# Gates of tiles 1 to 3 scattered into zeroed DRAM tables by GpSimd instead of spread by one-hot matmuls

## The chip, the cores and the metric

The kernel runs on one core of a Trainium2 chip. The metric is the device time of one execution in microseconds; the time shown is the median of three runs.

## The reference

Two layers of a decoder trunk over 512 tokens of 1024 channels, in float32. In each layer a token mixer (gated linear attention beside sliding-window attention) is followed by the PEER expert mixer, which is what the change touches:

```python
s = jnp.einsum('bthpd,pnd->bthpn', q, subkeys)          # 8 heads, 2 sides, 128 sub-keys
s_top, i_top = lax.top_k(s, 16)
cand = s_top[..., 0, :, None] + s_top[..., 1, None, :]   # 256 candidates
best, pos = lax.top_k(cand.reshape(B, T, 8, 256), 16)
experts = take_along_axis(i_top[0] * 128 + i_top[1], pos)
gates = jax.nn.softmax(best, axis=-1)
a = jnp.einsum('td,tkd->tk', hx, u[e])                   # 16384 experts
y = jnp.einsum('tk,tkd->td', g * jax.nn.gelu(a), v[e])
```

So each token picks 8 x 16 = 128 of 16384 experts, with a gate each; an expert that two heads of a token pick counts with the sum of both gates.

## The kernel before

The tokens lie in four tiles of 128. All weights come from one DRAM stream in units of 128x1024 floats (512 KB). Every product is done in three matmuls on rounded upper and lower parts (`hi`, `lo`): ScalarE rounds a unit (`w_hi`, L598), and GpSimd (POOL, L1007) or VectorE (L1867) makes the lower part `w_lo` by a subtraction. `raw` holds four units, `w_hi` and `w_lo` two each, so a unit can be split only after the one two places ahead of it is used.

Each layer ends with the expert mixer. Its **up stretch** has 128 units of expert weights `u`: 24 matmuls of 128x512 (L1057 to L1059) give one unit's activations of all 512 tokens, ScalarE does the GeLU (`gel`, L923) and stores them in DRAM (`expert_act`). Its **sums** have 128 units of `v`: for tiles 1 to 3 the dense product of gate and activation of all 16384 experts is the one operand of 18 matmuls a unit (L1075 to L1077); for that SP loads pairs of activations (`a_in`, L554) and of gates (`g_in`, L556) and VectorE multiplies them (L1982). Tile 0 goes another way in both kernels: POOL gathers the 128 activations (L1012) and the 128 rows of `v` (L1020) of each token by indirect DMAs, and VectorE adds them (L2004).

The dense gates of tiles 1 to 3 are made during the up stretch. VectorE ranks the candidates of all heads (`experts_of`, L1841 on), finds each pick's expert number for one tile at a time (`pick_tile`, L1876 to L1916), and from unit 32 on builds one-hot rows of 4 tokens at a time (L1937, L1938, L1944). TensorE multiplies them between the units (L1432, 96 groups of 4 matmuls a layer), ScalarE and VectorE copy the product into `gatebuf`, and ScalarE stores it in DRAM six times a layer. POOL splits units 0 to 31, VectorE units 32 on.

Every engine runs its instructions in program order, and waits are by semaphores: `hi_ready` (unit rounded), `lo_ready` (unit split), `unit_used`, `gate_stored`, `gel_stored`, `w_ready` (gates times activations split). SP issues all loads from one queue in program order: 96 of the 256 copies of `v` rows into `expert_down` go between the loads of the up stretch, and at its end stand these lines, of which the later ones wait for the earlier ones:

```python
load_split(l, U_U + 124, 0)
for half in range(2):
    sp.wait_ge(gate_stored[half], 16 + (l + 1) * DT * 16)
for b in range(4):
    load_pair(b, b)
for n in range(125, NK):
    load_split(l, U_U + n, n % RAW)
```

Of the kernel before, what the change touches and what calls it, by code (L numbers as in the profile page):

```python
# [22 lines left out]
ALU = mybir.AluOpType  # L23
# [18 lines left out]
GT = 64  # L42
# [5 lines left out]
HOT = 4  # L48
# [117 lines left out]
def groups_before(e):  # L166

    return e * 32 * DT // HOT_UNITS
# [32 lines left out]
def trunk(nc, stream, x_in, c_in, cols_in, rows_in, w2_in, sub_in, rel_in, onehot_in, mask_in, const_in,  # L201
# [4 lines left out]
    gate_d = nc.dram_tensor("expert_gate", (DSEQ // GT, P, NK, GT), F32, kind="Internal").ap()  # L206
# [79 lines left out]
    picked = at("picked", Z + 73, [P, 3, PICKS])  # L286
# [6 lines left out]
    topf_0 = at("topf_0", Z + 100, [P, 16, TOPK])  # L293
    best_0 = at("best_0", Z + 101, [P, PH, TOPK])
    posi_0 = at("posi_0", Z + 101.5, [P, PH, TOPK], U32)
    match_0 = at("match_0", Z + 0, [P, PICKS, TOPK])
    half_i0 = at("half_i0", Z + 8, [P, PICKS], U32)
    half_f0 = at("half_f0", Z + 8.5, [P, PICKS])
    picked_0 = at("picked_0", Z + 9, [P, 2, PICKS])
    gden_0 = at("gden_0", Z + 10, [P, 16])  # L300
    e_id = at("e_id", Z + 10.5, [P, PICKS])
    same_i = at("same_i", Z + 108, [P, 2, 4, P])
    idxT = at("idxT", Z + 100, [P, TT, 4, P])
    hot_j = at("hot_j", Z + 0, [P, HOT, 4, P], F32R)
    hot_i = at("hot_i", Z + 8, [P, HOT, 4, 2, P], F32R)
# [15 lines left out]
    g_in = at("g_in", Z + 72, [P, 4, DSEQ // GT, 2, GT])  # L321
# [13 lines left out]
    with ExitStack() as ctx:  # L335
        ps = ctx.enter_context(nc.psum_tensor("ps", [P, 8, 512], F32))

        def sem(name):
# [39 lines left out]
        out_ready, out_stored, down_lo, gate_upper = sem("out_ready"), sem("out_stored"), sem("down_lo"), sem("gate_upper")  # L378
        tile_done, row_tile = sem("tile_done"), sem("row_tile")
        x_half, half_sq, xn_act = sem("x_half"), sem("half_sq"), sem("xn_act")  # L380
        index_ready, down_stored, same_ready, row_added = (sem("index_ready"), sem("down_stored"), sem("same_ready"),
                                                         sem("row_added"))
# [50 lines left out]
        def _(sp):  # L433
# [26 lines left out]

            def load_listed(l, first, last):

                for p in range(first, last):
# [10 lines left out]
                    for n in range(copies_by(l, p - 1) if p else 0, copies_by(l, p)):  # L474
                        copy_down(l, n)

# [19 lines left out]
            for half in range(2):  # L496
                sp.sem_inc(gate_stored[half], 16)
            for l in range(DEPTH):
# [53 lines left out]
                def load_pair(pair, b):  # L552
# [3 lines left out]
                    sp.dma_start(g_in[:, b].rearrange("p c i t -> p c (i t)"),  # L556
                                 gate_d[:, :, src].rearrange("c j i t -> j c (i t)")).then_inc(ag_loaded[b], 16)
# [7 lines left out]
                for half in range(2):  # L565
                    sp.wait_ge(gate_stored[half], 16 + (l + 1) * DT * 16)
# [27 lines left out]
        def _(act):  # L594
# [180 lines left out]
            for l in range(DEPTH):  # L775
# [154 lines left out]
                with act.Fori(0, PICK0 // 4) as i:  # L930
                    experts(i, 4, 0)
                def gate_exp(tt):
                    def extra(b):
                        if b == 1:
                            act.wait_ge(gexp_in, l * TT + (tt or TT))
                            picks = best[:, tt] if tt else best_0[:]
                            act.activation(picks, picks, ACT.Exp).then_inc(gexp, 1)
# [1195 lines left out]
```

## Time and profile before

| | us |
|---|---|
| median of three runs (lowest to highest) | 3918.76 (3918.26 to 3919.43) |
| profiled execution: span | 3916.3 |
| TensorE busy | 3864.7 (99%) |
| VectorE busy | 2781.5 (71%) |
| ScalarE busy | 1523.5 (39%) |
| GpSimd busy | 1321.6 (34%) |

The span runs from the first to the last instruction of one profiled execution; the timed runs are 2.5 us longer than it. No other time of that execution is given. The engines in the profile are PE (TensorE matmul), PEld (its weight load), DVE (VectorE), ACT (ScalarE), POOL (GpSimd) and SP (the queue of loads). In a timeline, the bracket behind an instruction is the idle time of its engine before it, and what ended that. PEclk is the clock that TensorE was granted, as a share of full speed.

### The profile page before, as it was taken

The page shows a single profiled execution, that of the slowest core. Times are in us where ns is not written, and L with a number is a line of the kernel's source. Part 1 is how long each engine was busy: PE and PEld are TensorE (multiplying, and loading weights), DVE is VectorE, ACT ScalarE, POOL GpSimd, SP SyncE. Part 2 cuts the span into 40 slices and gives each one's busy share as a digit, 9 for nine tenths or more (in the row PEclk, how much of TensorE's full clock was granted, in tenths as well). Part 3 has the DMA queues.
Part 4 walks back from the last instruction along what each step waited for, and adds up shares of the span by engine and source line. Part 5 has one row for each costly group of instructions (what it writes and reads, how often), then busy time and mean ns, then how long its engine had stood idle before and what let it go on. Part 6 is the DMA issues. An engine that isn't in the chain of part 4 may idle for free.

```text
span 3916.3 us, 48823 instructions
## 1 busy us (share of the span) xinstructions
PE 3864.7 (99%) x18074; PEld 3129.0 (80%) x18074; DVE 2781.5 (71%) x4585; ACT 1523.5 (39%) x2251; POOL 1321.6 (34%) x758
## 2 busy tenths in 40 slices
PE   7999999999999999999999999999999999999999
PEld 5767878888888888888877678788888888888887
DVE  5736557987777758888776363589787776588886
ACT  4537433343333333333344373433433333433332
POOL 2432333440000017777334223334300000387772
PEclk9999999999999999999999999999999999999999
DMA  7635333667776579999746432237677765899995
GB/s 286 226 124 170 113 128 108 226 228 263 266 260 222 204 260 391 364 359 358 269 162 222 134 130 81 82 118 242 232 260 262 258 241 180 305 376 372 353 354 198
DMA packets 411869, 918.97 MB, mean 235 GB/s; under 512 B 38416, under 2 KB 176528, under 8 KB 410032
## 3 DMA queue, kind: packets, MB, share of 16 engines
q1 hardware_dynamic: 327664, 664.77, 49.2%
q0 software_dynamic: 45056, 134.38, 9.2%
q10 hardware_dynamic: 38976, 117.66, 7.8%
q8 instruction: 89, 1.46, 0.2%
q14 instruction: 84, 0.69, 0.1%
HBM read 794.00 MB, written 256.90 MB: 268 GB/s over the span
## 4 chain that ended last, share of the span: by engine, by line
PE 83%; issue 7%; DVE 4%; POOL 4%; ACT 1%; DMA 1%; ACTq 0%; POOLq 0%; SPq 0%; DVEq 0%
PE ps L1057 14%; PE ps L1058 14%; PE ps L1059 14%; PE ps L1075 10%; PE ps L1077 10%; PE ps L1076 10%; POOL w_lo L1007 4%; PE ps L1432 2%; PE ps L1333 1%; PE ps L1337 1%; PE ps L1335 1%; PE ps L1300 1%; PE ps L1314 1%; PE ps L1290 1%; PE ps L1251 1%
## 5 line engine op out<-in xcount | busy, mean ns | idle before, releaser
L598 ACT ACTIVATE w_hi<-raw 128x1024 fp32r<-128x1024 f32 x504 | 534.3, 1060 | 1595.1 <-PE ps L1059 1316.1
L1057 PE MATMUL ps<-h_hi,w_hi 128*128 128x512 f32 x2768 | 1086.5, 393 | 5.1 <-POOL w_lo L1007 3.5
L1058 PE MATMUL ps<-h_hi,w_lo 128*128 128x512 f32 x2768 | 1080.1, 390 | 0.0
L1059 PE MATMUL ps<-h_lo,w_hi 128*128 128x512 f32 x2768 | 1079.5, 390 | 0.0
L1007 POOL TENSOR_TENSOR w_lo<-raw,w_hi 128x1024 fp32r<-128x1024 f32 x242 | 614.4, 2539 | 1101.1 <-ACT w_hi L598 1101.1
L1012 POOL DMA_INDIRECT acts<-expert_act,e_act x256 | 381.6, 1491 | 1244.9 <-DMA expert_act<-gel 1167.5
L1057 PEld LDWEIGHTS ps<-h_hi,w_hi 128*128 128x128 f32 x2768 | 519.2, 188 | 122.4 <-issue 8.9
L1059 PEld LDWEIGHTS ps<-h_lo,w_hi 128*128 128x128 f32 x2768 | 518.5, 187 | 112.2
L1058 PEld LDWEIGHTS ps<-h_hi,w_lo 128*128 128x128 f32 x2768 | 518.8, 187 | 100.9
L1867 DVE TENSOR_TENSOR w_lo<-raw,w_hi 128x1024 fp32r<-128x1024 f32 x192 | 235.1, 1224 | 277.1 <-ACT w_hi L598 277.1
L1020 POOL DMA_INDIRECT down<-expert_down,e_row x256 | 325.3, 1271 | 210.6 <-DVE y L2004 87.8
L1076 PE MATMUL ps<-w_lo,g_hi 128*128 128x512 f32 x768 | 303.0, 395 | 0.0
L1075 PE MATMUL ps<-w_hi_more,g_hi 128*128 128x512 f32 x768 | 303.0, 395 | 0.0
L1077 PE MATMUL ps<-w_hi,g_lo 128*128 128x512 f32 x768 | 303.0, 395 | 0.0
L1076 PE MATMUL ps<-w_lo_more,g_hi 128*128 128x512 f32 x768 | 303.0, 395 | 0.0
L1075 PE MATMUL ps<-w_hi,g_hi 128*128 128x512 f32 x768 | 303.0, 395 | 0.0
L1077 PE MATMUL ps<-w_hi_more,g_lo 128*128 128x512 f32 x768 | 303.0, 395 | 0.0
L1944 DVE TENSOR_TENSOR hot_i<-same_i,idxT 128x1024 fp32r<-128x1024 f32 x192 | 234.2, 1220 | 0.0
L1076 PEld LDWEIGHTS ps<-w_lo,g_hi 128*128 128x128 f32 x768 | 144.7, 188 | 33.8
L1076 PEld LDWEIGHTS ps<-w_lo_more,g_hi 128*128 128x128 f32 x768 | 144.7, 188 | 33.8
L1075 PEld LDWEIGHTS ps<-w_hi_more,g_hi 128*128 128x128 f32 x768 | 144.7, 188 | 33.8
L1077 PEld LDWEIGHTS ps<-w_hi,g_lo 128*128 128x128 f32 x768 | 144.7, 188 | 33.8
(288 smaller groups left out, 6070.2 us busy)
## 6 DMA issues: line engine op xcount, KB each, us to landing
raw<-in_stream_dram SPq DMA_DIRECT2D x648, 512.0 KB, 3.5
expert_down<-in_stream_dram SPq DMA_DIRECT2D x256, 512.0 KB, 5.2
expert_act<-gel ACTq DMA_DIRECT2D x256, 256.0 KB, 2.1
raw_more<-in_stream_dram SPq DMA_DIRECT2D x128, 512.0 KB
expert_gate<-gatebuf ACTq DMA_DIRECT2D x12, 4096.0 KB, 12.9
a_in<-expert_act SPq DMA_DIRECT2D x128, 384.0 KB
g_in<-expert_gate SPq DMA_DIRECT2D x128, 384.0 KB
ada_first<-in_stream_dram SPq DMA_DIRECT2D x8, 1024.0 KB, 17.9
```

Of the source, the lines that this page charges most:

```text
L598: return act.activation(o, i, ACT.Copy)
L1007: pool.tensor_tensor(w_lo[:, s, :], raw[:, b, :], w_hi[:, s, :].bitcast(F32), ALU.subtract).then_inc(lo_ready, 1)
L1012: pool.indirect_dma_start(out=acts0[:, k:k + 1], out_offset=None, in_=act_d, in_offset=bass.IndirectOffsetOnAxis(ap=e_act[:, k:k + 1], axis=0)
L1020: pool.indirect_dma_start(out=down[k % VB][:], out_offset=None, in_=down_d[l], in_offset=bass.IndirectOffsetOnAxis(ap=e_row[:, k:k + 1], a ...
L1057: pe.matmul(o, w_hi[:, s, w], mov_hi[:, c, :], start=c == 0, stop=False)
L1058: pe.matmul(o, w_lo[:, s, w], mov_hi[:, c, :], start=False, stop=False)
L1059: mm = pe.matmul(o, w_hi[:, s, w], mov_lo[:, c, :], start=False, stop=c == KC - 1)
L1075: pe.matmul(o, sta_hi[:, 2 * q + kk, t], hi[:, w], start=first, stop=False)
L1076: pe.matmul(o, sta_hi[:, 2 * q + kk, t], lo[:, w], start=False, stop=False)
L1077: mm = pe.matmul(o, sta_lo[:, 2 * q + kk, t], hi[:, w], start=False, stop=last)
L1867: tt_op(w_lo[:, lowered % 2, :], raw[:, lowered % RAW, :], w_hi[:, lowered % 2, :].bitcast(F32), ALU.subtract).then_inc(lo_ready, 1)
L1944: tt_op(hot_i[:, n % HOT], same_i[:, n % 2].unsqueeze(2).to_broadcast([P, 4, 2, P]), both_parts.unsqueeze(3).to_broadcast([P, 4, 2, P]), A ...
```

## The change

The gates are no longer multiplied out. Each layer has a DRAM table of 16384 x 384 floats (`gate_d`, 25.2 MB). SP fills it with zeros in 48 copies from a small table of zeros in DRAM (`clear_gates`), queued between the weight loads from the unit `U_SQ` on. In the up stretch VectorE works in four rounds of two heads, all tiles at once: candidates, expert numbers (`choose`), normalised gates (`weigh`), then `merge` for each head: it compares the head's 16 picks with all picks of earlier heads of the same token, and adds the gates of equal ones, so that a later write holds the sum. The exponentials of the four rounds stand on ScalarE behind units 7, 18, 31 and 46 (`EXP_AT`). POOL writes each pick's gate with an indirect DMA of 128 words (`put_gate`), 384 per layer (8 heads, 3 tiles, 16 picks); one head's puts of a tile wait for those of the head before. POOL splits units 0 to 51 (`LOW0`), with two puts behind each split from unit 12 (`SCATTER0`) on; VectorE splits the units from 52 on. The gathers of tile 0 are as before, and start behind the last put. `g_in` is loaded from the table in the layout of `a_in`.

```diff
-HOT_UNITS = 80
+LOW0 = 52
+SCATTER0 = 12
+EXP_AT = (7, 18, 31, 46)
+CLEARS = 48
...
+            def clear_gates(l, n):
+                rows = gate_d[l].rearrange("(n p r f) o -> n p r (f o)", n=CLEARS, p=P, f=512)
+                sp.dma_start(rows[n], zero_d.unsqueeze(1).to_broadcast([P, NK * P * DSEQ // (CLEARS * P * 512), 512])
+                             ).then_inc(gate_cleared, 16)
...
-                    sp.dma_start(g_in[:, b].rearrange("p c i t -> p c (i t)"),
-                                 gate_d[:, :, src].rearrange("c j i t -> j c (i t)")).then_inc(ag_loaded[b], 16)
+                    sp.dma_start(g_in[:, b], gate_units[l][src].rearrange("i j t -> j i t")).then_inc(ag_loaded[b], 16)
...
-                for half in range(2):
-                    sp.wait_ge(gate_stored[half], 16 + (l + 1) * DT * 16)
+                for tt in range(DT):
+                    sp.wait_ge(gate_put[tt], (l + 1) * PICKS * 16)
...
+            def put_gate(l, n):
+                h, tt, c = n // (DT * TOPK), n // TOPK % DT, n % TOPK
+                if tt == 0 and c == 0:
+                    pool.wait_ge(picked_ready, l * PH + h + 1)
+                if c == 0 and h:
+                    pool.wait_ge(gate_put[tt], 16 * (l * PICKS + h * TOPK))
+                pool.indirect_dma_start(out=gate_d[l],
+                                        out_offset=bass.IndirectOffsetOnAxis(ap=gate_i[:, tt, h, c:c + 1], axis=0),
+                                        in_=gate_v[:, tt, h, c:c + 1], in_offset=None
+                                        ).then_inc(gate_put[tt], 16)
...
-                pool.wait_ge(index_ready, l + 1)
+                pool.wait_ge(gate_cleared, (l + 1) * CLEARS * 16)
+                lowered = SCATTER0
+                for n in range(DT * PICKS):
+                    if n % 2 == 0 and lowered < LOW0:
+                        split(l * N_SPLIT + U_U + lowered, lowered % RAW)
+                        lowered += 1
+                    put_gate(l, n)
...
-                                for q in range(4):
-                                    o = ps[:, 4 + n % 2 * 2 + q // 2, q % 2 * 256:q % 2 * 256 + 256]
-                                    mm = pe.matmul(o, hot_j[:, n % HOT, q, :],
-                                                   hot_i[:, n % HOT, q].rearrange("p a b -> p (a b)"),
-                                                   start=True, stop=True)
...
+                def merge(h):
+                    own, n = gate_v[:, :, h, :], h * TOPK
...
+                    both = [P, DT, TOPK, n]
+                    hit = same[:, :DT * TOPK * n].rearrange("p (t k m) -> p t k m", t=DT, k=TOPK)
...
+                    step(tt_op(hit, mine, earlier, ALU.is_equal))
+                    step(tt_op(hit, hit, weights, ALU.mult))
+                    step(dve.tensor_reduce(own, hit, AX_X, ALU.add))
+                    tt_op(own, own, gate_r[:, :, h, :], ALU.add).then_inc(picked_ready, 1)
...
+                for g in range(4):
+                    experts_of(2 * g)
+                    experts_of(2 * g + 1)
+                    choose(g)
+                    weigh(g)
+                    merge(2 * g)
+                    merge(2 * g + 1)
+                while lowered < 124:
+                    lower_next()
```

What POOL does in the up stretch, before: the last splits of its loop, then the gathers of tile 0 (`acts`, `down`).

```order
L1007 TENSOR_TENSOR w_lo<-raw,w_hi 128x1024 [waits hi_ready]
L1031 REGISTER_ALU
L1031 COMPARE_AND_BRANCH
L1012 DMA acts_144<-expert_act,e_act 128x1 [waits gate_stored1,gel_stored0,gate_stored0,gel_stored1,down_stored,index_ready]
L1012 DMA acts_144<-expert_act,e_act 128x1 x15
L1020 DMA down_157<-expert_down,e_row 128x1024
```

And POOL there now: the first split behind the loop and its puts (`expert_gate`), the last split, and the last puts ahead of the gathers.

```order
L975 TENSOR_TENSOR w_lo<-raw,w_hi 128x1024 [waits hi_ready,gate_cleared]
L991 DMA expert_gate<-gate_v,gate_i 6291456x1 [waits picked_ready]
L991 DMA expert_gate<-gate_v,gate_i 6291456x1
L975 TENSOR_TENSOR w_lo<-raw,w_hi 128x1024 [waits hi_ready]
L991 DMA expert_gate<-gate_v,gate_i 6291456x1 x2
...
L991 DMA expert_gate<-gate_v,gate_i 6291456x1 [waits gate_put2]
L991 DMA expert_gate<-gate_v,gate_i 6291456x1 x15
L980 DMA acts_133<-expert_act,e_act 128x1 [waits gel_stored1,gel_stored0,down_stored]
L980 DMA acts_133<-expert_act,e_act 128x1 x15
```

Between its splits POOL now issues two puts, behind the last split 304 more, and the gathers come behind all of them.

SP at the end of the up stretch of layer 0, now (`a_in`, `g_in`: the first loads for the sums; `raw`: units 125 to 127, then the first units of the sums):

```order
L427 DMA raw<-in_stream_dram 128x1024 [waits lo_ready] x29
L556 DMA a_in<-expert_act 128x2x384 [waits gel_stored0,gate_put2,gel_stored1,gate_put1,gate_put0]
L558 DMA g_in<-expert_gate 128x2x384
...
L427 DMA raw<-in_stream_dram 128x1024 [waits lo_ready] x3
L443 DMA raw<-in_stream_dram 128x1024 [waits lo_ready] x4
```

The order is that of before; the wait ahead of the first `a_in` was for two semaphores `gate_stored`, and is now for the three of the puts.

VectorE in the third round, now: the wait for the exponentials, then merge 4 (`same` holds the comparisons):

```order
L1843 TENSOR_REDUCE gden<-best 128x8 [waits gexp,dve_step]
L1844 RECIPROCAL gden<-gden 128x8 [waits dve_step]
L1846 TENSOR_TENSOR gate_132<-best,gden 128x32 [waits dve_step]
L1847 TENSOR_TENSOR gate_r<-best,gden 128x3x32
L1860 TENSOR_TENSOR same<-gate_f 128x3072 [waits dve_step]
L1861 TENSOR_TENSOR same<-same,gate_r 128x3072 [waits dve_step]
L1862 TENSOR_REDUCE gate_v<-same 128x3x16 [waits dve_step]
L1863 TENSOR_TENSOR gate_v<-gate_v,gate_r 128x3x16 [waits dve_step]
```

Merge h works on 768h elements a partition, 768 in the first and 5376 in the last; before, VectorE had the one-hot rows in this place.

## Rows read from the trace of the kernel before

**Rows 1.** The page: span, busy time and its share by engine.

```profile
span 3916.3 us, 48823 instructions
...
PE 3864.7 (99%) x18074; PEld 3129.0 (80%) x18074; DVE 2781.5 (71%) x4585; ACT 1523.5 (39%) x2251; POOL 1321.6 (34%) x758
```

**Rows 2.** Timeline of PE, both up-stretches' ends: start us, us, engine, line.

```profile
696.21 0.44 PE L1057 MATMUL ps<-h_hi,w_hi 128*128 128x512 f32 x1
...
1394.62 0.39 PE L1057 MATMUL ps<-h_hi,w_hi 128*128 128x512 f32 x1
...
1395.30 0.39 PE L1057 MATMUL ps<-h_hi,w_hi 128*128 128x512 f32 x1
...
1440.19 0.40 PE L1075 MATMUL ps<-w_hi,g_hi 128*128 128x512 f32 x1
...
2632.56 0.44 PE L1057 MATMUL ps<-h_hi,w_hi 128*128 128x512 f32 x1
...
3375.62 0.40 PE L1075 MATMUL ps<-w_hi,g_hi 128*128 128x512 f32 x1
```

**Rows 3.** Layer 0's stretch, tile hot_i alone: us, busy (x) of PE, PEld, DVE.

```profile
696.20:1440.40 744.20, 58.91 (x384) 56.91 (x384) 117.12 (x96) 1.00 0.67 238
```

**Rows 4.** Timeline of POOL, indirect gathers (in brackets: idle before).

```profile
1450.21 0.94 POOL L1012 DMA_INDIRECT acts<-expert_act,e_act  x1 [0.30 <-issue]
...
1472.50 1.70 POOL L1012 DMA_INDIRECT acts<-expert_act,e_act  x1 [0.30 <-issue]
```

**Rows 5.** Timeline of DVE, what ran beside the last gather.

```profile
1472.43 0.95 DVE L1987 TENSOR_TENSOR g_lo<-a_in,g_hi 128x768 fp32r<-128x768 f32 x1
```

**Rows 6.** Timelines of POOL and DVE, splits beside the picks of layer 0.

```profile
823.65 2.39 POOL L1007 TENSOR_TENSOR w_lo<-raw,w_hi 128x1024 fp32r<-128x1024 f32 x1 [3.06 <-ACT w_hi L598]
829.46 4.19 POOL L1007 TENSOR_TENSOR w_lo<-raw,w_hi 128x1024 fp32r<-128x1024 f32 x1 [3.42 <-ACT w_hi L598]
834.90 3.91 POOL L1007 TENSOR_TENSOR w_lo<-raw,w_hi 128x1024 fp32r<-128x1024 f32 x1 [1.25 <-ACT w_hi L598]
...
829.09 2.29 DVE L1893 TENSOR_TENSOR match<-match,topf 128x2048 f32<-128x2048 f32 x1
...
836.58 4.37 DVE L1893 TENSOR_TENSOR match<-match,topf 128x2048 f32<-128x2048 f32 x1
```

**Rows 7.** Lines of DVE: op, tiles, shapes xcount | busy us, mean ns.

```profile
L1867 DVE TENSOR_TENSOR w_lo<-raw,w_hi 128x1024 fp32r<-128x1024 f32 x192 | 235.1, 1224 | 277.1 <-ACT w_hi L598 277.1
...
L1888 DVE TENSOR_TENSOR match<-const,half_f 128x2048 f32<-128x2048 f32 x16 | 36.7, 2293 | 0.6
...
L1897 DVE TENSOR_REDUCE picked<-match 128x128 f32<-128x2048 f32 x16 | 36.5, 2284 | 0.4
```

**Rows 8.** Timelines of DVE and ACT: candidates, their end, split, lower part.

```profile
702.71 3.63 DVE L1841 TENSOR_TENSOR cand<-top 128x256 f32<-128x256 f32 x4
...
791.63 1.53 DVE L1919 COPY topf<-topf 128x256 f32<-128x256 f32 x1
...
1424.14 1.06 ACT L598 ACTIVATE w_hi<-raw 128x1024 fp32r<-128x1024 f32 x1 [3.89 <-PE ps L1059]
...
1425.24 1.23 DVE L1867 TENSOR_TENSOR w_lo<-raw,w_hi 128x1024 fp32r<-128x1024 f32 x1 [4.21 <-ACT w_hi L598]
```

**Rows 9.** Timeline of SP, layer 0: first loads for the sums.

```profile
1394.35 0.38 SPq L554 DMA_DIRECT2D a_in<-expert_act  x1
...
1402.24 8.26 SPq L435 DMA_DIRECT2D raw<-in_stream_dram  x3
```

**Rows 10.** The page: DMA issues by tiles, with median us to landing.

```profile
raw<-in_stream_dram SPq DMA_DIRECT2D x648, 512.0 KB, 3.5
...
expert_act<-gel ACTq DMA_DIRECT2D x256, 256.0 KB, 2.1
```

**Rows 11.** Stretches: us, busy (x) by engine, PEclk, DMA share, GB/s.

```profile
250.00:560.00 310.00, 309.41 (x1658) 238.47 (x1657) 171.87 (x323) 151.76 (x311) 101.78 (x42) 1.00 0.41 137
...
1955.00:1990.00 35.00, 30.83 (x140) 25.14 (x139) 30.48 (x35) 20.41 (x37) 4.80 (x2) 0.90 0.15 51
```

More of the change, by code:

```diff
@@ L47 @@
 SPLITS = 4
-HOT = 4
 ROW0 = 9
@@ L163, in row_unit_of, with clears_by @@
     return ROW0 + k * (NK - 1 - ROW0) // PICKS
-def groups_before(e):
-    return e * 32 * DT // HOT_UNITS
+def clears_by(l, p):
+    first, last = PLACE[l]["w", U_SQ] - START[l], PLACE[l]["w", U_U - 8] - START[l]
+    return CLEARS * min(max(p - first + 1, 0), last - first) // (last - first)
 def pairs_lowered_at(n):
@@ L205, in trunk @@
     act_units = act_d.rearrange("(i j t) o -> i j (t o)", i=NK, j=P)
-    gate_d = nc.dram_tensor("expert_gate", (DSEQ // GT, P, NK, GT), F32, kind="Internal").ap()
+    gate_d = [nc.dram_tensor(f"expert_gate{l}", (NK * P * DSEQ, 1), F32, kind="Internal").ap() for l in range(DEPTH)]
+    gate_units = [g.rearrange("(i j t) o -> i j (t o)", i=NK, j=P) for g in gate_d]
+    zero_d = nc.dram_tensor("zeros", (P, 512), F32, kind="Internal").ap()
     down_d = [nc.dram_tensor(f"expert_down{l}", (NK * P, D), F32, kind="Internal").ap() for l in range(DEPTH)]
@@ L475, in load_listed @@
                         copy_down(l, n)
+                    for n in range(clears_by(l, p - 1) if p else 0, clears_by(l, p)):
+                        if l == 0 and n == 0:
+                            sp.wait_ge(zeros_stored, 16)
+                        clear_gates(l, n)
             sp.dma_start(silu_first[:], c_in).then_inc(c_loaded, 16)
@@ L495, in _ @@
                 load_first(c)
-            for half in range(2):
-                sp.sem_inc(gate_stored[half], 16)
+            sp.wait_ge(zeros_made, 1)
+            sp.dma_start(zero_d, zeros[:]).then_inc(zeros_stored, 16)
             for l in range(DEPTH):
@@ L973, in _ @@
-                for e0 in range(0, HOT_UNITS + 4, 4):
-                    experts(0, 4, HOT0 + e0, gates_after(e0))
+                experts(0, 4, 0)
+                for e0 in range(4, 52, 4):
+                    experts(0, 4, e0, gate_exp(e0))
+                with act.Fori(13, 31) as i:
+                    experts(i, 4, 0)
                 def pair_hi(j):
@@ L979, in pair_hi @@
                     copy(g_hi[:, j // 4 % 2, j % 4 * 2:j % 4 * 2 + 2, :], a_in[:, j % 4]).then_inc(w_hi_ready, 1)
-                for e0 in range(HOT0 + HOT_UNITS + 4, 124, 4):
-                    experts(0, 4, e0, gate_exp(0) if e0 == 120 else None)
                 experts(0, 4, 124, pair_hi)
```

277 lines of the change are left out of this document (81 added, 196 removed).

## The prediction, made before the run

> **What bounds the kernel now.** I read the page first [rows 1]: TensorE is busy 99% of a span of 3916.3 us, so a change saves what it takes off TensorE and costs what makes TensorE wait. The three timed runs have a median of 3918.76 us, 2.5 us above the profiled span; the sum below is made on the span and carried over to the median.
>
> The change lies in the up projection of the experts, once per layer. The timeline of PE [rows 2] bounds it: unit 1 starts at 696.21 us, the first matmul of the sums at 1440.19, and in layer 1 at 2632.56 and 3375.62. Three matmuls start 0.68 us apart where nothing lies between them, so one unit of 24 takes 5.44 us. The 127 units after unit 0 would need 690.9 us and take 744.0 and 743.1. The difference, 53.1 and 52.2 us, is the one-hot matmuls (384 per layer [rows 3]), the transposes ahead of them and their short waits.
>
> Three more views tell what the new work will meet. The timeline of POOL tells that an indirect DMA of 128 single words holds POOL for 0.94 us, plus 0.30 of idle, and 1.70 us in another place [rows 4]; there VectorE ran an instruction with two SBUF inputs from 1472.43 to 1473.38 [rows 5], and the DMA ended 0.82 us after that. So a put waits for the rest of such an instruction. Next, POOL's splits of 2.39 us [rows 6]: beside a two-input instruction of VectorE that was already running one takes 4.19, its own 2.3 after that one's end; and one of VectorE (2.29) takes 4.37 when a split (834.90) has the turn. Whoever runs first holds the other up. Last, the timeline of SP [rows 9]: the first loads for the sums are issued at 1394.35, and the weights of unit 125 stand behind eight of them, at 1402.24.
>
> **The change part by part, for one layer; times are those of layer 0.**
>
> *Removed from TensorE:* 53.1 and 52.2 us, 105.3 in both layers. Left alone, the stretch would end at 696.2 + 690.9 = 1387.1 instead of 1440.2. VectorE loses its one-hot work, ScalarE its copies and stores of gates; neither is on the path.
>
> *ScalarE's new waits:* it now waits for VectorE ahead of the exponentials behind units 7, 18, 31 and 46, with its next split and GeLU queued behind. VectorE took from 702.71 to 791.63 for the candidates of eight heads [rows 8], 11.1 us each, so it is ready for the first at 725, ahead of unit 7's end at 696.2 + 7 x 5.44 = 734; each later round leaves 10 to 20 us. I take 0.
>
> *Tables of zeros:* 48 copies of 0.5 MB per layer are queued on SP between weight loads, and read and write DRAM. In the stretches that take them the DMA engines are busy 41% of the time in layer 0 [rows 11]. One copy more per load of the same size leaves them under full, and each load is issued four units ahead. I take 0; if this cover were gone, a copy of 0.5 MB at the 137 GB/s of that row would hold a load for 4 us.
>
> *POOL, units 12 to 51.* POOL must split one unit per 5.44 us, as before, but now issues two puts with each: 2.39 + 2 x (0.94 + 0.30) = 4.87 us. The slack is 0.57 us a unit, 23 us over the 40 units. No trace shows a scatter; the nearest row is the gather of 128 words, whose instruction handles as many words, and I take its 0.94. VectorE now works beside this. Three of its four rounds fall here, each with four blocks of two inputs of about 2.3 us (compares of 128x2048, 2.29 [rows 7], and products of the same size), and the seven merges, with two such instructions each. From 2.29 us for 2048 elements and 1.22 for 1024 [rows 7] an instruction costs 0.15 us + 1.04 ns an element; merge h has 768h elements, so 0.15 + 0.80h us, and the 14 sum to 47 us. POOL loses what its running instruction doesn't cover; I take 0.8 us of each block as covered: 12 x 1.5 = 18, and 47 - 14 x 0.8 = 36. That is 54 us lost; 23 are slack, and 31 make TensorE wait, because POOL splits only two units ahead. The bounds are 0 (it all fits between) and 54.
>
> *VectorE's own lateness, inside those 31 us.* ScalarE does the last exponentials behind unit 46, which ends at 696.2 + 46 x 5.44 = 946.5, so at about 950. Merges 6 and 7 with their reductions (2.28 us for 2048 elements [rows 7], the same rate) need 3 x 4.95 + 3 x 5.75 + 2 = 34 us: 984. VectorE takes over the lower parts at unit 52, due to start at 973.7. So 11 us are lost here even if POOL meets no collision; the two delays overlap, so I count the larger.
>
> *POOL, the other 304 puts.* Split 51 and its two puts would be done at 962.8 (unit 49 done) + 1.2 + 2.4 + 2.5 = 969; with the 31 us, at 1000. From there POOL only puts. VectorE lowers one unit per 5.44 us (1.22 us, two inputs [rows 7]); a put that starts in it loses about 0.5 on average. (5.44 - 0.5) / 1.24 = 4 puts a unit, 1.36 us each, 413 us: the last is issued at 1413 and lands about 2.1 us later (the nearest row, a store [rows 10]): 1415.
>
> *What waits for the last put.* SP's first loads for the sums now wait for it, 21 us later than the 1394.35 of before, and queued behind them are the weights of units 125 to 127. So: 1415 + 7.9 for the eight loads [rows 9] + 3.5 to landing [rows 10] + 1.06 on ScalarE + 1.23 on VectorE [rows 8] and 0.3 between them = 1429: unit 125. TensorE should have come there at 1387.1 + 31 - 16.3 = 1402, so it stands idle for 27 us. Units 125 to 127 take 16.3: the sums start at 1445.5, 5 us later than before. TensorE's clock adds to it: between the layers, around a 4-us pause, the granted clock of 35 us is 0.90 [rows 11], the rest at 1.00 and some at half (1.2 GHz): 3.5 us lost. I take that once a layer: 9 us later in all.
>
> POOL's gathers for the sums start with the sums, as they did, and the loop over the sums keeps its loads. Sum: 2 x 9 = 18 us on the span, 3934; on the median **3937 us**. So the 105 us taken off TensorE are spent on waiting for POOL.
>
> *A rule against the row.* In rows 4 and 5 a gather waits for a tensor_tensor of VectorE. The Trainium skill ("SBUF — State Buffer", Who interferes with whom) says that a VectorE instruction with two SBUF inputs holds up only GpSimd instructions that read SBUF, and infers that descriptor generation, needing the write interface, is not stalled by tensor_tensor. By that rule the puts would run at 1.24 us throughout, which makes the time of the first rival below, against 3937 by the rows. The trace disagrees for indirect DMAs: 1.70 us against 0.94.
>
> **The rivals.**
>
> *Faster: the puts slip between.* Places: units 12 to 51 and the gate at unit 125. If puts pay nothing for VectorE, 80 of them cost only slack and the other 304 take 304 x 1.24 = 377 us: 969 + 11 + 377 = 1357, ahead of the 1394 that SP reaches anyway; only VectorE's 11 us stay. The sums start at 1398, 42 us earlier: 3918.8 - 84 = **3835 us**. For it: many gathers took 0.94 beside busy VectorE. Against it: the row of 1.70. The Trainium skill's rule named above speaks for it. The sign turns where the last put lands: at 1415 + (1440.2 - 1449) = 1406 it is no change, 9 us earlier than my sum.
>
> *Slower still: a scatter costs more than a gather.* Where a put takes 1.1 instead of 0.94, four and the lost 0.5 no longer fit in one unit: 1.40 + 0.13 each, 304 x 1.53 = 465 us, 52 more, and 80 x 0.16 = 13 more ahead of that: 65 us a layer, 3937 + 130 = **4067 us**. For it: no scatter is in the trace. Against: the same 128 words and indices.
>
> *The zeros are late or hold up loads:* 4 us at a few loads; some 20 us, within the forecast's own range.
>
> **How the numbers follow.** The forecast has a chance of 0.55, the first rival 0.31, the second 0.13. The forecast's own range is 3900 to 3985: between 13 and 47 us lost in units 12 to 51 move the last put by about 18 us either way, 36 in two layers, and a second slow-clock stretch per layer adds 7. The range of all takes in the first rival's 3835 and, since larger prices of a scatter are less likely, the second's up to 4065. A measurement here can tell about 0.2% (8 us) from no change; the forecast's range crosses that band in its lower part, with 0.10 in it and 0.04 below. So faster 0.35, same 0.10, slower 0.55.
>
> **What would show it.** In the profile after: no matmul on hot_i; the stretch with pauses of TensorE between units 20 and 51 behind POOL's splits, some 30 us; POOL busy without a break from unit 12 on, puts of 0.94 and longer ones beside VectorE's merges; four puts a unit after unit 52; the last put near 1413 us; one idle time of TensorE of 20 to 30 us before unit 125; the sums at 1440 to 1455. I am wrong if the last put lands before 1394, if unobstructed puts take clearly other than 0.94 us, or if TensorE waits for weights ahead of the up projection.

## The result, and the profile after

The change makes the kernel slower by 0.7%: 3945.6 us (median of 4 runs, 3944.0 to 3946.6) against 3918.5 before on the same chip, a ratio of 1.0068 with a 95% interval of 1.0054 to 1.0083. The prediction was 3937 us, slower, with a range of 3835 to 4065.

The page of the changed kernel, the lines that answer to [rows 1], then the head of the chain of waits and the group of the puts (busy us, mean ns):

```profile
span 3944.0 us, 47278 instructions
...
PE 3794.1 (96%) x17288; PEld 3052.4 (77%) x17288; DVE 2387.7 (61%) x3882; ACT 1398.6 (35%) x2029; POOL 2292.1 (58%) x1566
...
PE 63%; POOL 24%; issue 6%; DVE 4%; ACT 2%; DMA 1%; SPq 0%; ACTq 0%; POOLq 0%; DVEq 0%
...
L991 POOL DMA_INDIRECT expert_gate<-gate_v,gate_i x768 | 870.0, 1133 | 222.5 <-issue 221.7
```

TensorE is busy 70.6 us less, and the span is 27.7 us longer: TensorE now waits, and 24% of the chain that ended last runs over POOL. The timeline of PE in the up stretches shows where; it answers to [rows 2] (unit 1, unit 12, unit 52, unit 125 and the first matmul of the sums, layer 0; then unit 1, 12, 52, 125 and the sums of layer 1; in brackets the idle time before and its releaser):

```profile
700.30 0.44 PE L1041 MATMUL ps<-h_hi,w_hi 128*128 128x512 f32 x1
...
760.23 0.39 PE L1041 MATMUL ps<-h_hi,w_hi 128*128 128x512 f32 x1
...
1012.94 0.39 PE L1041 MATMUL ps<-h_hi,w_hi 128*128 128x512 f32 x1
...
1436.35 0.79 PE L1041 MATMUL ps<-h_hi,w_hi 128*128 128x512 f32 x1 [26.13 <-DVE w_lo L1874]
...
1454.75 0.40 PE L1059 MATMUL ps<-w_hi,g_hi 128*128 128x512 f32 x1
...
2647.20 0.44 PE L1041 MATMUL ps<-h_hi,w_hi 128*128 128x512 f32 x1
...
2707.12 0.39 PE L1041 MATMUL ps<-h_hi,w_hi 128*128 128x512 f32 x1
...
2961.84 0.39 PE L1041 MATMUL ps<-h_hi,w_hi 128*128 128x512 f32 x1
...
3385.61 0.79 PE L1041 MATMUL ps<-h_hi,w_hi 128*128 128x512 f32 x1 [26.49 <-DVE w_lo L1874]
...
3403.94 0.40 PE L1059 MATMUL ps<-w_hi,g_hi 128*128 128x512 f32 x1
```

Units 1 to 12 run at 5.45 us each, undisturbed. The 40 units from 12 to 52 would take 217.7 us and take 252.7 and 254.7: 35.0 and 37.0 us are lost there. These losses are what the text calls the pauses. Units 52 to 124 run at 5.44 again, then come 26.1 and 26.5 us of idle time ahead of unit 125. Against [rows 2] the sums start 14.6 us later in layer 0 and 28.3 in layer 1, which is the whole loss.

**The pauses** are not all waiting. The windows of units 12 to 52 of layer 0 and of 4.85 us behind one stop, then the timeline of PE at the last two stops:

```profile
760.23:1012.94 252.71, 229.68 (x961) 185.84 (x960) 215.30 (x308) 70.77 (x89) 224.66 (x124) 0.95 0.63 212
985.06:989.91 4.85, 4.85 (x11) 3.79 (x12) 4.82 (x3) 0.00 (x0) 4.34 (x3) 0.50 0.65 216
```

```profile
985.06 0.79 PE L1041 MATMUL ps<-h_hi,w_hi 128*128 128x512 f32 x1 [5.76 <-POOL w_lo L975]
...
1004.62 0.79 PE L1041 MATMUL ps<-h_hi,w_hi 128*128 128x512 f32 x1 [6.05 <-POOL w_lo L975]
```

TensorE is idle for 23.0 of the 35.0 us, 21.5 of them in five stops of 2.6 to 6.1 us behind POOL's splits. For the other 12.0 us it is busy and slow: behind four of the five stops its granted clock is 0.50 (1.2 GHz) for some 3 to 6 us and its matmuls start 0.43 us apart instead of 0.23, which adds up to 9.4 us; the rest is small delays. In layer 1 the idle time is 23.0 us as well, and the time at the lower clock costs 11.5.

Why POOL's splits are late is seen in the timelines of POOL and DVE around unit 50 of layer 0 (L991 a put, L975 a split; L1860 and L1861 the compare and the product of a merge, L1862 its reduction):

```profile
973.53 5.03 POOL L991 DMA_INDIRECT expert_gate<-gate_v,gate_i  x1 [0.30 <-issue]
978.58 6.35 POOL L975 TENSOR_TENSOR w_lo<-raw,w_hi 128x1024 fp32r<-128x1024 f32 x1
...
989.91 6.44 POOL L991 DMA_INDIRECT expert_gate<-gate_v,gate_i  x1 [0.17 <-issue]
996.65 5.46 POOL L991 DMA_INDIRECT expert_gate<-gate_v,gate_i  x1 [0.30 <-issue]
1002.14 2.36 POOL L975 TENSOR_TENSOR w_lo<-raw,w_hi 128x1024 fp32r<-128x1024 f32 x1
...
972.77 4.96 DVE L1860 TENSOR_TENSOR same<-gate_f 128x4608 f32<-128x4608 f32 x1
977.77 4.96 DVE L1861 TENSOR_TENSOR same<-same,gate_r 128x4608 f32<-128x4608 f32 x1
...
989.75 5.74 DVE L1860 TENSOR_TENSOR same<-gate_f 128x5376 f32<-128x5376 f32 x1
995.52 5.76 DVE L1861 TENSOR_TENSOR same<-same,gate_r 128x5376 f32<-128x5376 f32 x1
1001.32 5.75 DVE L1862 TENSOR_REDUCE gate_v<-same 128x48 f32<-128x5376 f32 x1
```

The first put starts 0.76 us after a compare and ends 0.83 us after the compare's end (972.77 + 4.96 = 977.73, 978.56); the split behind it waits in the same way for the product. The next two puts wait out the last merge. Each block of VectorE with two SBUF inputs costs POOL one instruction's wait: 4.1, 4.0, 5.5 and 4.5 us over 0.96 and 2.39. The reduction of 5.75 us, with one input, costs nothing: the split inside it takes 2.36.

**After unit 52** the same shows on a small scale. Timelines of POOL and DVE (L1874 is VectorE's lower part):

```profile
1042.51 1.13 POOL L991 DMA_INDIRECT expert_gate<-gate_v,gate_i  x1 [0.31 <-issue]
...
1047.73 1.28 POOL L991 DMA_INDIRECT expert_gate<-gate_v,gate_i  x1 [0.30 <-issue]
...
1418.14 0.96 POOL L991 DMA_INDIRECT expert_gate<-gate_v,gate_i  x1 [0.30 <-issue]
...
1041.58 1.23 DVE L1874 TENSOR_TENSOR w_lo<-raw,w_hi 128x1024 fp32r<-128x1024 f32 x1 [4.00 <-ACT w_hi L599]
1046.96 1.22 DVE L1874 TENSOR_TENSOR w_lo<-raw,w_hi 128x1024 fp32r<-128x1024 f32 x1 [4.16 <-ACT w_hi L599]
```

A put that overlaps a lower part ends 0.83 us after it (1042.81 and 1043.64; 1048.18 and 1049.01). Four puts fill a unit, 1.356 us each over 304 puts, and the last of 384 ends at 1419.1.

**What waits for it**, in the timelines of SP (answering to [rows 9]) and DVE:

```profile
1420.39 0.38 SPq L556 DMA_DIRECT2D a_in<-expert_act  x1
...
1425.00 0.96 DVE L1896 TENSOR_TENSOR a_in<-a_in,g_in 128x768 f32<-128x768 f32 x1 [23.16 <-DMA g_in<-expert_gate]
...
1435.00 1.23 DVE L1874 TENSOR_TENSOR w_lo<-raw,w_hi 128x1024 fp32r<-128x1024 f32 x1 [1.57 <-ACT w_hi L599]
```

The row of the windows for the idle time (columns as in [rows 11]):

```profile
1410.00:1441.00 31.00, 4.87 (x13) 3.70 (x13) 7.23 (x7) 3.81 (x5) 6.96 (x8) 0.56 0.61 212
```

SP's first load for the sums goes out 26 us later than in [rows 9], 1.3 us behind the last put; the weights of unit 125 stand behind it, and their lower part is done at 1436.2. The granted clock of this stretch is 0.56, so most of it is at 1.2 GHz, and the restart with it: the first matmul of unit 125 takes 0.79 us instead of 0.39, and units 125 to 127 take 18.4 us instead of 16.3.

**A loss that the prediction had at nothing** lies ahead of the stretch. Unit 0 starts at 693.5 us, 4.1 later than before. The copies of zeros crowd the DMA engines: the windows (the DMA share is the last column but one) of the changed kernel, and of the kernel before:

```profile
480.00:500.00 20.00, 20.00 (x88) 16.33 (x88) 11.74 (x12) 5.22 (x6) 7.93 (x4) 1.00 0.93 341
```

```profile
480.00:500.00 20.00, 20.00 (x89) 16.33 (x88) 11.74 (x12) 5.12 (x6) 7.61 (x5) 1.00 0.53 177
```

ScalarE then waits for a weight load, and TensorE stops at 536.7 us for 3.3 us (timelines of ACT and PE), with the granted clock at 0.93 in the 20 us from 540:

```profile
536.44 1.06 ACT L599 ACTIVATE w_hi<-raw 128x1024 fp32r<-128x1024 f32 x1 [5.42 <-DMA raw<-in_stream_dram]
...
539.97 0.80 PE L1059 MATMUL ps<-w_hi,h_hi 128*128 128x512 f32 x1 [3.29 <-POOL w_lo L975]
```

In layer 1 nothing is lost ahead of the up stretch.

### The profile page after: what moved, and what is told of

It is laid out like the page before. It is cut to its first block, busy times and chain, and to the rows that moved or that the text cites. A ratio compares the mean times of both kernels' runs of the same rounds, so it can differ in the third digit from the quotient of the medians.

```text
span 3944.0 us, 47278 instructions
## 1 busy us (share of the span) xinstructions
PE 3794.1 (96%) x17288; PEld 3052.4 (77%) x17288; DVE 2387.7 (61%) x3882; ACT 1398.6 (35%) x2029; POOL 2292.1 (58%) x1566
## 4 chain that ended last, share of the span: by engine, by line
PE 63%; POOL 24%; issue 6%; DVE 4%; ACT 2%; DMA 1%; SPq 0%; ACTq 0%; POOLq 0%; DVEq 0%
POOL expert_gate L991 20%; PE ps L1059 10%; PE ps L1061 10%; PE ps L1060 10%; PE ps L1041 8%; PE ps L1043 8%; PE ps L1042 8%; POOL w_lo L975 4%; PE ps L1316 1%; PE ps L1320 1%; PE ps L1318 1%; PE ps L1283 1%; PE ps L1297 1%; DMA raw<-in_stream_dram 1%; ACT w_hi L599 1%
## 5 line engine op out<-in xcount | busy, mean ns | idle before, releaser
L975 POOL TENSOR_TENSOR w_lo<-raw,w_hi 128x1024 fp32r<-128x1024 f32 x282 | 721.3, 2558 | 1015.4 <-ACT w_hi L599 1014.1
L991 POOL DMA_INDIRECT expert_gate<-gate_v,gate_i x768 | 870.0, 1133 | 222.5 <-issue 221.7
L1874 DVE TENSOR_TENSOR w_lo<-raw,w_hi 128x1024 fp32r<-128x1024 f32 x152 | 186.2, 1225 | 627.1 <-ACT w_hi L599 627.1
L1000 POOL DMA_INDIRECT down<-expert_down,e_row x256 | 320.5, 1252 | 217.7 <-DVE y L1918 97.7
L1059 PEld LDWEIGHTS ps<-w_hi,g_hi 128*128 128x128 f32 x768 | 144.7, 188 | 33.8
```

The source lines that it names most:

```text
L975: pool.tensor_tensor(w_lo[:, s, :], raw[:, b, :], w_hi[:, s, :].bitcast(F32), ALU.subtract).then_inc(lo_ready, 1)
L991: pool.indirect_dma_start(out=gate_d[l], out_offset=bass.IndirectOffsetOnAxis(ap=gate_i[:, tt, h, c:c + 1], axis=0), in_=gate_v[:, tt, h, ...
L1000: pool.indirect_dma_start(out=down[k % VB][:], out_offset=None, in_=down_d[l], in_offset=bass.IndirectOffsetOnAxis(ap=e_row[:, k:k + 1], a ...
L1059: pe.matmul(o, sta_hi[:, 2 * q + kk, t], hi[:, w], start=first, stop=False)
L1874: tt_op(w_lo[:, lowered % 2, :], raw[:, lowered % RAW, :], w_hi[:, lowered % 2, :].bitcast(F32), ALU.subtract).then_inc(lo_ready, 1)
```

## The experiments

Theory: what comes off TensorE is paid back to POOL at two places, (a) pauses in units 12 to 51, because puts and splits wait out VectorE's instructions with two SBUF inputs (the slow restarts of TensorE are counted with them), and (b) idle time ahead of unit 125, because the last put is late and the weights stand behind it. The main rivals: the put has a rate of its own; VectorE is late by itself. Ratios are against the kernel before, with 95% intervals.

### 1. The sums' loads behind the last weights (on b)

```diff
-load_split(l, U_U + 124, 0)
+for n in range(124, NK): load_split(l, U_U + n, n % RAW)
+for n in range(RAW): load_down(l, n)
 for tt in range(DT): sp.wait_ge(gate_put[tt], (l + 1) * PICKS * 16)
...
-experts(0, 4, 124, pair_hi)              # ScalarE
+experts(0, 4, 124)
...
-lower_next()                             # VectorE
-for j in range(4): product(j)
+while lowered < NK: lower_next()
+split_down(0); split_down(1)
+for j in range(4): product(j)
```

> Only the order of the queues at the end of the up projection differs: SP loads the weights of units 125 to 127 and the first four down weights ahead of its wait for the puts, VectorE lowers these units ahead of the first products, ScalarE rounds the first products behind unit 127. My theory (part of the saved time is paid back because units 125 to 127 stand behind the wait for the last put): TensorE no longer idles 26 us ahead of unit 125; units 125 to 127 run from about 1410 to 1427 us; the last put stays at about 1419, the first product follows at about 1425, the sums start at about 1430 instead of 1455 (layer 0). About 24 us a layer: 3897 us (3890 to 3905). Rival (the sums themselves need the gates so late that it makes no difference, the idle time only moves to a place ahead of the sums): 20 us and more of idle ahead of the sums, 3940 to 3946 us.

Measured: 3915.1 us, ratio 0.9991 (0.9981 to 1.0001): the change's whole loss is gone, but only 30 of the 48 us came, and the time lies outside the theory's range. Unit 125 starts at 1410.7 without a gap; the sums start at 1436.8. The rows that say why (timelines of PE and ACT):

```profile
1436.77 0.80 PE L1060 MATMUL ps<-w_hi,g_hi 128*128 128x512 f32 x1 [9.56 <-DVE g_lo L1902]
...
1431.25 1.56 ACT L598 ACTIVATE g_hi<-a_in 128x768 fp32r<-128x768 f32 x2
```

The idle time of (b) was the queue order, as the theory says. But the new order has a wait of its own: ScalarE rounds the first products only behind unit 127 and two down weights, and VectorE makes no lower part of a product before the fourth product.

### 2. No merges (on a)

```diff
-if h == 0:
+if h < PH:
     dve.tensor_copy(own, gate_r[:, :, h, :]).then_inc(picked_ready, 1)
     return
```

> Left out: the summing of picks of equal experts over heads (each head's gates are written as they are). My theory (the pauses of TensorE in units 12 to 51, about 35 us a layer, come from VectorE's two-input instructions that hold up POOL's splits, the merges above all, and from VectorE being late at unit 52): the pauses fall below 10 us a layer, unit 52 starts some 28 us earlier, the last put and the end of unit 124 move earlier together, so the idle time of 26 us ahead of unit 125 stays. 2 x 28 us: 3889 us (3880 to 3905). Rival (the two puts with each split fill POOL by themselves, merges or not): the pauses stay at 30 us and more, 3935 to 3946 us.

Measured: 3881.8 us, ratio 0.9907 (0.9891 to 0.9924). Units 12 to 52 take 220.6 us in layer 0, so the pauses fall from 35.0 to 2.9. The idle time stays, as foreseen: the timeline of PE has it ahead of unit 125.

```profile
1405.52 0.79 PE L1041 MATMUL ps<-h_hi,w_hi 128*128 128x512 f32 x1 [27.75 <-DVE w_lo L1874]
```

### 3. A short lower part after unit 52 (on b, and on the put's own rate)

```diff
+part_w = slice(0, 16 if lowered < 124 else 1024)
-tt_op(w_lo[:, lowered % 2, :], raw[:, lowered % RAW, :], w_hi...
+tt_op(w_lo[:, lowered % 2, part_w], raw[:, lowered % RAW, part_w], w_hi...
```

> Left out: for units 52 to 123 VectorE computes only 16 of the 1024 columns of the lower part (an instruction of about 0.1 us in place of 1.22). My theory (a put cannot begin while VectorE runs an instruction with two SBUF inputs, so each unit's lower part takes 1.2 of 5.44 us away from POOL and four puts share the rest): puts after unit 52 come every 1.24 to 1.28 us instead of 1.356, the last of layer 0 ends at about 1393 instead of 1419, the idle time ahead of unit 125 is under 3 us; 2 x 25 us: 3895 us (3888 to 3905). Rival (1.356 us is the put's own rate, by the rule that such an instruction does not hold up descriptor generation): pitch 1.35 to 1.36, the last put at 1419, 3940 to 3946 us.

Measured: 3887.7 us, ratio 0.9923 (0.9906 to 0.9939), at the lower edge of the theory. The puts come every 1.262 us, the last of layer 0 ends at 1392.05, and there is no idle time ahead of unit 125. The put's own rate is 0.96 + 0.30 us; the other 0.09 was VectorE's.

### 4. The lower part from PSUM

```diff
+copy(ps[:, 4 + 2 * s:6 + 2 * s, :], raw[:, b, :])        # ScalarE, units 54 to 125
 copy(w_hi[:, s, :], raw[:, b, :]).then_inc(hi_ready, 1)
...
-tt_op(w_lo[...], raw[...], w_hi[...], ALU.subtract)      # VectorE
+tt_op(w_lo[...], ps[:, 4 + 2 * s:6 + 2 * s, :], w_hi[...], ALU.subtract)
```

> The whole computation. For units 54 to 125 ScalarE copies the raw weights to PSUM as well (1.06 us more of its time a unit), and VectorE computes the lower part from PSUM and SBUF instead of from two SBUF tiles. Theory A (it is the second SBUF input that locks POOL out): puts after unit 52 come every 1.24 to 1.30 us, the last of layer 0 by about 1400, idle ahead of unit 125 under 8 us, 3893 to 3912 us. Theory B (any instruction of VectorE of 1.2 us on SBUF holds a put up as long): pitch 1.35 to 1.36, last put 1419, 3940 to 3950 us. Rival (the put's own rate): as B; the run with the short lower part tells it from B.

Measured: 3889.5 us, ratio 0.9929 (0.9913 to 0.9946), a little below the numbers of theory A. The puts come every 1.264 us. VectorE's instruction is as long as before, and the put that starts inside it is not held up (timelines of POOL and DVE, and the last put):

```profile
1043.11 0.96 POOL L993 DMA_INDIRECT expert_gate<-gate_v,gate_i  x1 [0.30 <-issue]
...
1048.15 0.96 POOL L993 DMA_INDIRECT expert_gate<-gate_v,gate_i  x1 [0.30 <-issue]
...
1390.26 0.96 POOL L993 DMA_INDIRECT expert_gate<-gate_v,gate_i  x1 [0.30 <-issue]
...
1042.45 1.23 DVE L1878 TENSOR_TENSOR w_lo<-ps,w_hi 128x1024 fp32r<-128x1024 f32 x1 [4.28 <-ACT w_hi L599]
1047.83 1.22 DVE L1878 TENSOR_TENSOR w_lo<-ps,w_hi 128x1024 fp32r<-128x1024 f32 x1 [4.16 <-ACT w_hi L599]
```

So it is the second SBUF input that holds a put up. The Trainium skill ("SBUF — State Buffer", Who interferes with whom) says that an instruction of VectorE with at most one SBUF input, outside its two-port modes, does not contend with GpSimd; these rows agree. Which part of a put waits, its reading of indices and gates from SBUF or another, no run here separates.

### 5. The merges through PSUM as well (on a)

```diff
+step(dve.tensor_copy(ps[:, 2, 0:DT * TOPK], gate_f[:, :, h, :]))
+for tt in range(DT):
+    hit, mine = ps[:, 4:8, :]..., ps[:, 2, tt * TOPK:tt * TOPK + TOPK]...
     step(tt_op(hit, mine, earlier, ALU.is_equal))
     step(tt_op(hit, hit, weights, ALU.mult))
     step(dve.tensor_reduce(own[:, tt, :], hit, AX_X, ALU.add))
```

> The whole computation: the kernel with the lower parts from PSUM, and in it the merges too work through PSUM (a head's own indices are copied there, the compare and the product are made tile by tile in PSUM, so that neither has two SBUF inputs). My theory (the pauses in units 12 to 51 come from the merges' two SBUF inputs, which hold POOL's puts and splits up): the longest put falls from 6.4 to below 3 us, the pauses of TensorE from about 35 to about 12 us a layer; what stays is VectorE's lateness at unit 52, since its last two merges start only behind the exponentials of unit 46. 3889 - 2 x 22 = 3845 us (3832 to 3862). Rival (VectorE holds POOL up as long from PSUM, or the pauses come from VectorE's lateness alone): pauses of 30 us and more, 3880 to 3895 us.

Measured: 3855.3 us, ratio 0.9839 (0.9822 to 0.9855). The longest put falls from 6.44 to 2.40 us. The pauses are 17.1 us in layer 0 (about 12 were expected), and 14.0 of them are one gap (timelines of POOL, DVE and PE; L1865 is the merge's product, which the split inside it does not wait for):

```profile
966.23 2.38 POOL L977 TENSOR_TENSOR w_lo<-raw,w_hi 128x1024 fp32r<-128x1024 f32 x1 [0.64 <-ACT w_hi L599]
...
965.92 1.77 DVE L1865 TENSOR_TENSOR ps<-ps,gate_r 128x1536 f32<-128x1536 f32 x1
...
995.32 0.79 PE L1043 MATMUL ps<-h_hi,w_hi 128*128 128x512 f32 x1 [14.03 <-DVE w_lo L1880]
```

With POOL free, VectorE's lateness at unit 52 comes to light, behind the collisions that had covered it.

### 6. No puts at all

```diff
-sp.wait_ge(gate_put[tt], (l + 1) * PICKS * 16)
+sp.wait_ge(gate_cleared, (l + 1) * CLEARS * 16)
...
-put_gate(l, n)
```

> Left out: all 768 puts (the gates of tiles 1 to 3 stay zero); the zero copies, the merges and the loads that follow are made. My theory (pauses need the puts: a put that waits out a merge's instruction stands ahead of a split; alone, a split of 2.4 us has 3 us to spare in each unit): pauses under 15 us a layer in units 12 to 51, most of them VectorE's lateness at unit 52, no idle ahead of unit 125: 3918.8 - 105 + 4 + 2 x 10 = 3838 us (3825 to 3850). Rival (the merges hold the splits up by themselves): pauses of 30 us and more a layer, 3870 us and more.

Measured: 3852.9 us, ratio 0.9834 (0.9818 to 0.9851), 3 us above the range of the theory. The pauses are 16.4 us in layer 0, 10.5 of them one gap at unit 52, where VectorE is late. The splits that its blocks hold up without any put make TensorE wait 2.8 us in two stops; the rest, 3.1 us, is about what the run without merges keeps too (2.9). The time is only 2.4 us below the run before, which suggests that with the merges and lower parts through PSUM the 768 puts cost little; the two runs differ in more than the puts, and both wait for VectorE at unit 52.

### 7. Exponentials earlier (is VectorE's lateness part of the loss?)

```diff
-EXP_AT = (7, 18, 31, 46)
+EXP_AT = (7, 18, 30, 42)
```

> The changed kernel with one table changed: exponentials behind units 7, 18, 30 and 42 instead of 7, 18, 31 and 46, so VectorE begins its last two merges some 19 us earlier. Theory A (part of the 35 us of pauses is VectorE's lateness at unit 52, as the prediction counted 11 us): unit 52 of layer 0 starts 8 to 14 us earlier than 1013, the idle time ahead of unit 125 stays; 3945 - 2 x 11 = 3923 us (3915 to 3930). Theory B (the pauses are all the merges holding POOL up, whenever they run): unit 52 within 3 us of 1013, 3938 to 3946 us.

Measured: 3945.6 us, ratio 1.0067 (1.0052 to 1.0083): theory B. Units 12 to 52 take 253.1 us (762.0 to 1015.1) against 252.7, though VectorE now stands idle ahead of its first lower part (timeline of DVE):

```profile
1011.11 1.23 DVE L1874 TENSOR_TENSOR w_lo<-raw,w_hi 128x1024 fp32r<-128x1024 f32 x1 [20.31 <-ACT w_hi L599]
```

In the changed kernel the lateness lies wholly inside the pauses that the collisions make.

### 8. Zeros spread over more loads

```diff
-first, last = PLACE[l]["w", U_SQ] - START[l], ...
+first, last = PLACE[l]["w", U_V] - START[l], ...
```

> The changed kernel, with the 48 copies of zeros per layer spread over more loads (from the first value unit on instead of from the first query and key unit of the sliding attention). My theory (in layer 0 the copies crowd the DMA engines between 480 and 540 us, a weight load comes late, TensorE stops 2.6 us and runs at half clock for 3.4): no gap near 537 us, unit 0 of the up projection at 689 to 690 us instead of 693.5, the rest as before: about 3941 us. Rival (the copies cost a stop wherever they stand): a gap of 2 us and more remains somewhere ahead of unit 0, which starts at 693 us or later, 3944 to 3946 us.

Measured, in a single run: 3942.4 us. The DMA share of 480 to 500 us is 0.76 instead of 0.93, the gap near 537 us is 1.5 us instead of 3.3, and unit 0 starts at 690.5: 3.0 of the 4.1 us come back. The gap is shorter but not gone, so the result lies between theory and rival. The two last kernels below have the zeros in the same places and start unit 0 at 690.6 and 690.2; all kernels with the zeros as they came start it between 691.6 and 695.3. So where the copies stand matters. That it is their crowding which delays the load fits the shares, and is not shown apart from the place.

### 9. All together, and two repairs

First 5 with the order of 1 and the exponentials of 7:

> The whole computation: as the run before, with the queues at the end of the stretch in the order of the first experiment and the exponentials behind units 7, 18, 30 and 42 instead of 7, 18, 31 and 46. My theory: VectorE is no longer late at unit 52 (972 to 982 us), pauses under 6 us a layer, the last put by 1365, no idle time ahead of unit 125 or of the sums, which start at 1393 to 1402 us in layer 0: 3818 us (3808 to 3835). Rival (VectorE's work as a whole is too long for units 12 to 51, whenever the exponentials come): pauses stay at 10 us and more, 3840 us and more.

Measured: 3863.6 us, ratio 0.9858 (0.9842 to 0.9875), slower than experiment 5 and above the theory's range. Two gaps remain (timeline of PE, layer 0):

```profile
989.75 0.79 PE L1044 MATMUL ps<-h_hi,w_hi 128*128 128x512 f32 x1 [8.76 <-DVE w_lo L1881]
...
1412.84 0.79 PE L1062 MATMUL ps<-w_hi,g_hi 128*128 128x512 f32 x1 [7.06 <-DVE g_lo L1908]
```

VectorE has no idle time left before unit 52 and is still done only at 988 us: the rival. And the order of experiment 1, good where the put is the last to come, now makes the sums late: the loads for the sums stand behind four down weights that wait for the lower parts of units 124 to 127, and go out at 1397.9 with the last put done at 1360.4. So, next, POOL splits up to unit 55, the down weights go back behind the loads for the sums, and the zeros are spread as in 8:

```diff
-LOW0 = 52
+LOW0 = 56
...
-for n in range(RAW): load_down(l, n)     # ahead of the wait for the puts
```

> The whole computation: lower parts and merges through PSUM; exponentials behind units 7, 18, 30 and 42; POOL splits up to unit 55 and VectorE takes over at 56; the weights of units 125 to 127 are loaded ahead of the wait for the puts (the down weights stay behind it), and the products stand behind VectorE's work on unit 126; zeros spread as in the eighth run. My theory: VectorE is done with the merges at about 988 us and takes over at unit 56, due at about 998, so the pauses are under 5 us a layer; the last put at about 1373 us, with units 125 to 127 in front of it no idle time above 3 us; sums start at about 1396 in layer 0 (1410 in the run without these moves): 3825 us (3816 to 3838). Rival (pair loads and products behind a later last put cost as much as the pauses gave): idle ahead of the sums of 8 us and more, 3840 to 3856 us.

Measured (the tenth run of the next expectation): 3838.5 us, ratio 0.9795 (0.9782 to 0.9809), at the edge of both. Units 12 to 52 take 220.6 us, the last put ends at 1369.3, nothing waits ahead of unit 125. One gap remains (timeline of PE):

```profile
1397.54 0.76 PE L1062 MATMUL ps<-w_hi,g_hi 128*128 128x512 f32 x1 [6.06 <-DVE w_lo L1913]
```

ScalarE had the products from 1378.5 on and rounded the first at 1393.6, behind its work on unit 127. The last edit moves that:

```diff
-experts(0, 4, 124)
-for j in range(4): pair_hi(j)
+experts(0, 4, 124, lambda b: pair_hi(b - 1) if b else None)
+pair_hi(3)
```

> The whole computation: as the tenth run, but ScalarE rounds the first three products between its work on units 125, 126 and 127 instead of behind all of it. In the tenth run the products were ready at 1378.5 to 1385 and ScalarE rounded the first at 1393.6, TensorE idle from 1391.5 to 1397.5. My theory: this order alone holds the sums up, so the idle time falls below 1 us and the sums of layer 0 start at about 1392; 3838.5 - 2 x 5.5 = 3827 us (3822 to 3833). Rival (the down weights or the products' lower parts on VectorE are late as well): idle ahead of the sums of 4 us and more, 3835 to 3840 us.

Measured: **3821.2 us**, ratio 0.9750 (0.9737 to 0.9764), 2.5% faster than the kernel before, 3.2% faster than the change as it came, and 1 us below the theory's range. The page:

```profile
PE 3765.1 (99%) x17288; PEld 3034.0 (79%) x17288; DVE 2398.9 (63%) x3972; ACT 1527.3 (40%) x2165; POOL 2182.4 (57%) x1574
```

The timeline of PE, where the sums of layer 0 start:

```profile
1390.96 0.40 PE L1061 MATMUL ps<-w_hi,g_hi 128*128 128x512 f32 x1
```

The sums of layer 0 start 49.2 us earlier than in [rows 2], nearly all of the 53.1 that the one-hot matmuls took, and TensorE is busy 99% again. The gain between the medians was more than expected (17.4 us instead of 11). The traces differ by 14.4 us (spans 3833.0 and 3818.6): the sums start 6.6 us earlier in layer 0 and 13.5 in layer 1, of which 6.6 come from layer 0, 0.7 from between the layers and 6.2 from layer 1's own gap. The rest lies in the run before: the execution profiled there was its fastest, 3.5 us below its median.

## Why the prediction was right

The sign, the two places and the reason were those of the forecast; the median is 9 us above it. That it is so near is in part luck: in units 12 to 51 the idle time was counted 8 us a layer too long, and 12 to 14 us a layer of slow running were not counted.

- *One-hot work off TensorE*: 105.3 us in both layers, borne out by the last run: its sums start 49.2 us earlier in layer 0, with 2.9 us of pauses left in units 12 to 52.
- *POOL in units 12 to 51*: its loss was predicted at 54 us a layer, and 52.3 are measured (38.6 in the 80 puts over 0.96 us each, 13.7 in the 40 splits over 2.37). The price per block was right: the four waits of the last two merges, at 0.8 us covered, were to be 18.2 us and are 18.0. That the merges are what matters is shown by experiments 2 and 5. Of these 54 us, 23 were taken as slack and 31 as waiting; TensorE is idle for only 23.0 us in either layer, so more was absorbed than the slack of 23, and why was not followed up.
- *VectorE's own lateness*, said to be 11 us inside those 31: right. Moving it alone changes nothing (experiment 7), and it comes out once the collisions are gone (10.5 us in experiment 6, 14.0 in 5, 8.8 in 9).
- *The puts after unit 52*: 1.36 us each, measured 1.356; the last issued at 1413, measured 1418.1, behind the zeros' 4 us and pauses 4 us longer than counted. The nearest row, the gather's 0.94, held for the scatter: the undisturbed put takes 0.96.
- *The idle time ahead of unit 125*: 27 us, measured 26.1 and 26.5. Experiments 1, 3 and 4 show the cause from two sides, by the order and by the rate.
- *The clock*: the term that was sized worst. It was taken once a layer, at 3.5 us, for the long stop ahead of unit 125, and 3.5 more stood in the range. That stop costs 2.1 and 2.0 us in units 125 to 127, but the short stops in units 12 to 51 cost 9.4 us in layer 0 and 11.5 in layer 1. The busy time shows it too: TensorE is busy 70.6 us less than before, and in the last run, with the same number of matmuls, 99.6 us less.
- *Zeros at nothing*: wrong too. The DMA share that I took as cover, 0.41, was the mean of 250 to 560 us; where the copies stand it was 0.53, and they made it 0.93. 4.1 us in layer 0, none in layer 1.

The sum, from 18 us: - 8.0 and - 8.0 for idle time in units 12 to 51, + 12.0 and + 14.0 for slow running there, + 4.1 for zeros, - 0.9 and - 0.5 for the idle time ahead of unit 125, - 2.9 for the clock behind it: 27.8, and the span is 27.7 longer.

The first rival (puts slip between VectorE's instructions, 3835 us) falls with experiments 3 and 4: a put does wait for a tensor_tensor with two SBUF inputs. That goes against the Trainium skill's inference ("SBUF — State Buffer", Who interferes with whom) that descriptor generation is not stalled by one: 5.03 and 6.44 us in place of 0.96. What the rival said of the time without collisions was near: experiment 5 takes them away and reaches 3855, with 17 us of pauses a layer left where the rival counted 11, and with its further repairs experiment 9 reaches 3821. The second rival (a scatter at 1.1 us) falls with the 0.96.

## What to carry to other kernels

Where GpSimd issues indirect DMAs or splits, count VectorE's instructions with two SBUF inputs beside it: each costs GpSimd one wait for nearly its whole length. One operand moved to PSUM by an engine with time to spare takes the wait away at no cost to VectorE. Count a stop of TensorE with the slow matmuls behind it: here five short stops cost 9 to 12 us more, one long stop 2. When a late result gates a queue, look at what stands behind the gate without needing it, and look again when the result is no longer late: the same order gained 30 us in one kernel and was part of a loss in the next.

## What the runs showed of the hardware

- With one input from PSUM, VectorE's subtract of 128x1024 takes the same 1.23 us, and a put beside it is not held up (0.96); nor is a split (2.38) beside a product of 128x1536 with one input from PSUM. With both in SBUF a put took up to 6.44 and a split up to 6.35.
- A reduction of 5.75 us, one SBUF input, does not hold up a split beside it (2.36).
- A put held up by VectorE ends 0.83 to 0.86 us after VectorE's instruction, for instructions of 1.22 to 5.76 us.
- 26 us of idle TensorE cost 2 us more behind it: the granted clock of 1410 to 1441 us is 0.56, and the first matmul of unit 125 takes 0.79 us against 0.39. A stop of 5.8 us cost as much: 0.50 over the 4.85 us behind it, 2.4 us more.
